# Mixer D's gates in two halves: one beside the mixers, one among the output projections

## The edit

The uz steps move in the plan. Groups 0 and 1 (run ("uz", 0) of the weights) go beside mixers C and D: a third stream, which gives the gates of a block once the last d3 of that block has been put into the plan. Groups 2 and 3 (run ("uz", 1)) go into the passage: those of block 0 ahead of it, those of block tb + 1 among the projections of block tb. The first two loads of x of a passage behind an odd layer (steps xload) are issued at the start of that odd layer and no longer behind its gates. What a uz step does is not changed.

```diff
@@ -288,6 +290,7 @@
         self.slot = {}
         self.stored = {}
         self.same = {}
+        self.vdone = {}
 
     def turn(self, name):
         self.turns[name] = self.turns.get(name, -1) + 1
@@ -356,12 +359,15 @@
 
 def plan_passage(P, L):
 
+
     outs = [gen_out(P, L, tb) for tb in range(NTB)]
-    for tb in range(2):
+    gates = [gen_uz(P, L, tb, 1) if L % 2 else None for tb in range(NTB)] + [None]
+    for tb in range(2 if L % 2 == 0 else 0):
         P.step("xload", L=L, tb=tb)
+    alongside((2, gates[0]))
     for tb in range(NTB):
-        for _ in range(9 if tb == 0 else 5):
-            next(outs[tb], None)
+        n = 9 if tb == 0 else 5
+        alongside((n, islice(outs[tb], n)), (2, gates[tb + 1]))
         if tb == 0 and L % 2 == 0:
             P.step("oddload", L=L + 1)
         if tb + 1 < NTB:
@@ -572,7 +578,9 @@
         P.give(d["slot"])
     yield P.step("d1", d=d)
     yield P.step("d2", d=d)
-    yield P.step("d3", d=d, ps=P.bank())
+    st = P.step("d3", d=d, ps=P.bank())
+    P.vdone[L] = P.vdone.get(L, 0) + 1
+    yield st
 
 
 def gen_mixC(P, L, g, tb, s):
@@ -608,16 +616,29 @@
 
 def plan_odd(P, L):
     P.step("odd", L=L, ps=P.bank())
+    for tb in range(2):
+        P.step("xload", L=L, tb=tb)
     chunks = [(tb, tb * 4 + j) for tb in range(NTB) for j in range(TBS[tb][1] // 128)]
     d1 = windowed([later(gen_d1, P, L, tb, c) for tb, c in chunks], 3)
     mc = windowed([later(gen_mixC, P, L, g, tb, (g * NTB + tb) % 2) for g in range(4) for tb in range(NTB)], 2)
-    alongside((17 * 4, d1), (20 * 3, mc))
+    alongside((17 * 4, d1), (20 * 3, mc), (50, gen_uz_behind(P, L)))
+
+
+def gen_uz(P, L, tb, q):
+
+    for g in (2 * q, 2 * q + 1):
+        yield P.step("uz", L=L, g=g, tb=tb, slot=P.slot[L, ("uz", q)], ps=[P.bank(), P.bank()],
+                     uz=[P.turn("uz0"), P.turn("uz1")], last=tb == NTB - 1 and g % 2 == 1)
+        if tb == NTB - 1 and g % 2 == 1:
+            P.give(P.slot[L, ("uz", q)])
+
+
+def gen_uz_behind(P, L):
+
     for tb in range(NTB):
-        for g in range(4):
-            P.step("uz", L=L, g=g, tb=tb, slot=P.slot[L, ("uz", g // 2)], ps=[P.bank(), P.bank()], uz=[P.turn("uz0"), P.turn("uz1")],
-                   last=tb == NTB - 1 and g % 2 == 1)
-            if tb == NTB - 1 and g % 2 == 1:
-                P.give(P.slot[L, ("uz", g // 2)])
+        while P.vdone.get(L, 0) < 4 * tb + TBS[tb][1] // 128:
+            yield True
+        yield from gen_uz(P, L, tb, 0)
 
 
 def make_plan():
```

More of the change, by code:

```diff
@@ L1 @@
+from itertools import islice
 import numpy as np
```

## The computation

```python
p, c_z, u, v, d_z = split(h @ w_in)                 # five parts of 512 columns
# mixer C: causal pooling, windows 2/4/8/16, one per group of 128
y_c = einsum('btgc,gcd->btgd', pooled, pool_w) * pool_scale * silu(c_z)
# mixer D: v normalised, then mixed over time inside chunks of 128
vn = layernorm(v) * v_ln_g + v_ln_b
mixed = einsum('gts,bnsgc->bntgc', tril(spatial_w), chunks(vn)) + spatial_b
y_d = u * mixed * silu(d_z)                         # the gates
out = concatenate([y_c, y_d]) @ w_out               # residual: x = x + out
```

## The kernel as it stood

| | |
|---|---|
| time before, median of 3 | 2859.88 us (2822.01 to 2863.68) |
| the profiled execution | 2817.34 us, span of its slowest core 2816.3 us |
| spans of the 8 cores in it | 2787.5 to 2816.3 us, granted TensorE clock 0.800 to 0.809 |
| TensorE busy | 1885.2 us, 67% of the span |
| VectorE busy | 1361.8 us, 48% |
| ScalarE busy | 1230.5 us, 44% |
| ScalarE table loads | 82, of 1.283 us |
| gates of the first odd layer | from 1298.7 us to about 1358 us |
| gates of the second odd layer | from 2661.5 us to about 2722.7 us |

### Profiler output for the unedited kernel

One profiled execution on the slowest core, in us unless ns is written; L12 is line 12 of the kernel. 1 busy time (PEld: TensorE's weight loads), 2 busy tenths in 40 slices (PEclk: granted clock), 3 DMA queues, 4 the chain that ended last, 5 costly groups with the idle time before them and its releaser, 6 DMA issues.

```text
span 2816.3 us, 57525 instructions; the slowest of 8 cores (2787.5 to 2816.3 us)
## 1 busy us (share of the span) xinstructions
PE 1885.2 (67%) x20264; PEld 1010.2 (36%) x20264; DVE 1361.8 (48%) x2633; ACT 1230.5 (44%) x2567; POOL 370.9 (13%) x466
## 2 busy tenths in 40 slices
PE   1467567666666748867966666775776675786697
PEld 0133334333343433323423334442433343332343
DVE  1554554444445425665454554444444552466645
ACT  2554445435544523553244455453544553246313
POOL 0111221112112100000001221122112210000000
PEclk9887778667877779978987777876777776898798
DMA  7100000100000136216450000011000012641415
GB/s 176 25 2 2 16 2 13 36 24 2 1 17 2 32 97 225 47 23 98 120 134 1 1 2 17 2 34 37 2 2 17 2 19 53 207 124 20 57 45 194
DMA packets 80235, 135.45 MB, mean 48 GB/s; under 512 B 23504, under 2 KB 35024, under 8 KB 76368
## 3 DMA queue, kind: packets, MB, share of 16 engines
q1 hardware_dynamic: 73904, 94.79, 11.1%
q0 software_dynamic: 6048, 36.98, 7.9%
HBM read 126.69 MB, written 42.04 MB: 60 GB/s over the span
## 4 chain that ended last, share of the span: by engine, by line
PE 49%; ACT 15%; issue 15%; DVE 13%; DMA 7%; DVEq 1%; ACTq 0%; POOL 0%; SPq 0%; POOLq 0%
PE p L661 33%; ACT L977 3%; DMA work<-xT 2%; ACT work L977 2%; ACT work L967 2%; PE p L918 2%; DMA work<-xd 1%; DVE hT L1236 1%; PE p L754 1%; PE p L700 1%; PE p L765 1%; DVE work L1518 1%; DMA ws<-w_even 1%; ACT work L988 1%; DMA spool_s<-spool 1%
## 5 line engine op out<-in xcount | busy, mean ns | idle before, releaser
L661 PE MATMUL p<-hT,ws 128*128 128x512 bf16 (+2 forms) x4176 | 943.9, 392 | 17.3 <-DMA ws<-w_even 15.1
L661 PEld LDWEIGHTS p<-hT,ws 128*128 128x128 bf16 x4176 | 429.4, 114 | 457.7 <-issue 191.5
L700 PE MATMUL p<-work,cb 128*128 128x512 bf16 (+1 forms) x80 | 39.4, 492 | 304.7 <-DVE work L1313 170.2
L988 ACT ACTIVATE work<-work 128x512 bf16<-128x512 f32 (+1 forms) x200 | 105.1, 559 | 253.1 <-PE px L677 109.9
L1208 DVE SCALAR_TENSOR_TENSOR work<-p,der,work 128x512 f32<-128x512 f32 (+1 forms) x130 | 87.2, 670 | 230.3 <-ACT work L967 201.0
L1620 POOL TENSOR_TENSOR Hp<-Hsum,eend 128x128 f32<-128x128 f32 x128 | 64.2, 502 | 802.4 <-DVE Hsum L1361 794.6
L661 PE MATMUL p<-yTa,ws 128*128 128x512 bf16 (+1 forms) x640 | 150.6, 359 | 16.0 <-DVE work L1245 15.9
L1245 DVE TENSOR_TENSOR work<-work,p 128x512 f32<-128x512 f32 (+1 forms) x160 | 89.5, 602 | 146.3 <-DMA work<-xd 74.4
L661 PE MATMUL p<-yTb,ws 128*128 128x512 bf16 (+1 forms) x640 | 149.3, 357 | 0.0
L1322 DVE TENSOR_TENSOR work<-p,cb 128x512 bf16<-128x512 f32 (+1 forms) x144 | 91.2, 652 | 87.7 <-PE p L712 87.5
L700 PEld LDWEIGHTS p<-work,cb 128*128 128x128 bf16 x80 | 8.2, 102 | 321.1 <-issue 321.1
(11 more groups left out here) (192 smaller groups left out, 3682.6 us busy)
## 6 DMA issues: line engine op xcount, KB each, us to landing
xd<-work SPq DMA_DIRECT2D x96, 256.0 KB, 5.7
work<-xd SPq DMA_DIRECT2D x12, 2048.0 KB, 12.2
work<-xT SPq DMA_DIRECT2D x8, 2048.0 KB, 11.6
ws<-w_even POOLq DMA_DIRECT2D x14, 1024.0 KB, 8.2
ws<-w_odd POOLq DMA_DIRECT2D x14, 1024.0 KB, 12.3
yT<-work SPq DMA_DIRECT2D x32, 256.0 KB, 2.2
ws<-w_even POOLq DMA_DIRECT2D x8, 768.0 KB, 8.9
Hs<-swkv SPq DMA_DIRECT2D x8, 512.0 KB, 4.8
```

Of the source, the lines that this page charges most:

```text
L661: ins = mm(M.ps[ps[0]][:, cols], lhsT=M.WS[slot[0]][:, w0 + k * 128:w0 + (k + 1) * 128], rhs=src(k, sl), start=k == 0, stop=k == 7)
L700: mm(M.ps[s["ps"][0]][:, 0:n], lhsT=M.blk64, rhs=M.b[int(s["b"][0][1])][:, 0:n], start=True, stop=True).then_inc(*B.on("pe_proj", ("ps",) ...
L988: A(out=M.b[k % 2][:, 0:n], in_=M.xb[tb % 2][:, k, 0:n], func=AF.Square).then_inc(*B.on("act_norm", ("sq",) + s["b"]))
```

## On the chip

The kernel now needs 0.52% more time.

The kernel got slower. Its median is 2849.26 us (2841.9 to 2936.16, 20 runs) against 2829.56 us (2822.01 to 2909.41, 20 runs) for the kernel before, which was run again beside it. The ratio is 1.0052 with a 95% interval of 1.0026 to 1.0077, so about 15 us are lost; it leaves out executions in which one die ran disturbed. I read from the stages where time goes, and from the ratios how much.

The account below looks back on a forecast made before the run. Mixer stage bound by a chain between VectorE and ScalarE, gate stage by TensorE alone; 18 + 2 - 1 = 19 us per odd layer, 38 us in all, gave 2822 us, range 2772 to 2858 us.

Parts of the forecast that it names:

- Half of the gates, 30 us of matmuls, into the mixer stage: Mixer stage, per odd layer: about 30 us of TensorE work moves in, lengthening it 12 us, so 18 us gained.
- VectorE's share: Mixer stage: half the gate stage's 23.65 us of VectorE work, about 12 us, joins the engine carrying the chain.
- The other half into the output stage: Among the output projections: 30 us of gate work moves in, with 2 us given back per odd layer.
- The next weights' shorter lead: Output weights, needed about 7 us after the mixers instead of 60, cost 1 to 2 us per odd layer.
- The strongest way to a slower kernel: Gates wait on VectorE, mixer stage grows 30 us, output weights land 12 us later per layer: about 2884 us.

## Review

### Why the prediction was wrong

The prediction was 38 us faster (2822 us from 2859.88 us), by 18 us per odd layer in the mixers, 2 us in the output stage (the passage), less 1 us for late weights. Measured were some 15 us slower by the ratio of 1.0052, 2849.26 us against 2829.56 us for the kernel before in as many runs. That 2849.26 us lies within the range given, 2772 to 2858 us, is luck: the 2859.88 us from which I counted were the median of three executions and 30 us above the median of 20, and 38 us off the latter would have been some 2792 us.

The main cause: the gates (mixer D's projections with their SiLU and multiplies) were put where TensorE was busy anyway, so on balance none of its idle time was filled, in neither stage, and each half brought waits of its own. Taking them out made the gate stage 48.6 us shorter per odd layer; the mixer stage grew by 31 us, from 154.6 to 185.3 us, and the output stage by 30 us, from 89.5 to 119.4 us. TensorE's idle time in the first mixer stage was 50.8 us before and 53.1 us after. What shows the cause for the mixers is the run in which six of the seven gates of that stage were split and put elsewhere, the matmuls ahead of a step that TensorE waits for and the rest behind it: with the same work the stage took 168.4 us in place of 185.3 us, and the kernel was faster than before, at a ratio of 0.9938 (0.9913 to 0.9962). Of these 17 us some 10 were idle time of TensorE, and 6.5 came with a higher granted clock (0.90 in place of 0.85) for the same matmuls. In the output stage idle time grew too, from 13.5 to 20.4 us in the first odd layer of the slowest core.

- **Half of the gates, 30 us of matmuls, into the mixer stage, where TensorE has 58 idle us, for 12 us of lengthening.** This is the step that failed. It held an amount of work against an amount of idle time and didn't ask where either stands. Of the 58 us, 50.8 lie in the stage itself: one gap of 17.06 us behind a load of the pooling state, and the others of 0.5 to 7 us ahead of certain steps, while the plan puts most gates behind other projections. The two gates that came ahead of the large gap held up the projections that the issue of that load hangs on: it was issued 11.1 us later, and the gap stayed at 16.70 us. The lengthening of the stage was 31 us. With the gates' matmuls alone in those places it was 22 to 24 us, for seven gates of 3.5 us each (the gate stage's 59.3 us are 17 such units: 16 large gates, and 4 small ones of about a quarter). So they cost nearly all of their time.
- **VectorE's share.** I counted 12 us of its work as the price. With the gates' SiLU and multiplies alone in their places, the stage grew by 10 to 13 us: that size was right. The error was to take it for the whole, as if the matmuls came free with it. Matmuls alone and work alone add up to 32 to 36 us, a little over the 31 us of both.
- **The other half into the output stage, with 2 us given back.** Wrong in sign. That stage got six large gates and two small ones, 6 x 3.5 + 2 x 0.9 = 23 us of matmuls, and grew by 29 to 30 us. With this half of the change alone it grew as much, and the kernel was slower at a ratio of 1.0028 (1.0004 to 1.0053). I had read rightly that the waits for the norm's squares keep their place (8.7 us before, 9.5 us after), but missed that the gates of a block now stand right ahead of the projections that need them: TensorE waits 6.0 us in all for their last multiply, 1.6 to 2.0 us at a large block. Matmuls and these waits make up the 29 us.
- **The next weights' shorter lead, 1 to 2 us.** It cost nothing that shows: no wait of TensorE for a weight buffer, with a median landing of 11.7 us.
- **The strongest way to a slower kernel** had the mixers grow by the full 30 us, which they did, and weights late by 12 us, which they were not. Its mechanism, gates waiting for their turn on VectorE, was in part the other way round: VectorE waited 26.0 us for the gates' matmuls in the first mixer stage. The kernel stayed within 2% of before, to which I had given 0.66, but for no reason of mine.

The Trainium skill, in "Perfetto Trace Analysis", section Optimization Strategy, says that where the busiest engine changes between regimes "performance may be improved by interleaving those regimes". This case agrees only with half of it: interleaved by counts of steps it lost 0.5%, and with six gates of each mixer stage nearer to the gaps it won 0.6%. The Trainium skill, in "PSUM — Partial Sum Buffer", section Engine vs sequencer instructions, has the queues of ScalarE and VectorE as strict first in, first out, and TensorE's matmuls starting and completing in program order. The trace agrees: with the change VectorE stood 7.53 us at a gate's multiply, with pooling sums behind it that needed no gate.

What stays open: what a gate inside the gap of 17.06 us would bring, as all four v chunks of block 0 were through TensorE 18 us before it began and no run put one there, behind what issues the load; whether it is the place of the matmuls or that of the work behind them that made the faster run fast; why the gates of the output stage, put among the norm's matmuls, shorten that stage by 5.9 us in one layer and 1.5 us in the other and the kernel not at all; and how the 12 us per odd layer in the profiled executions go with the 15 us in all by the ratios, of which only a part is that the profiled execution of before was a quick one (2817.34 us, against 2822.01 us for the quickest of 20 timed).

### What to carry to other kernels

Idle time of an engine is only worth what can be put into a particular gap: list the gaps with their starts and releasers, strike those that lie ahead of the moved work's inputs, and price the rest at the smaller of gap and piece. Ask what a gap waits for as well: a piece put ahead of that only moves the gap, as it did here with the one of 17 us. When engines run one shared list, put a piece's matmuls right ahead of the step that waits, and what other engines do with their result behind that step; spreading pieces evenly by count puts them at busy places as easily. And do not let a piece's result be needed by the very next step: the 1.6 to 2.0 us for which TensorE waited for the multiplies came back at one large block after the other.

### What the runs showed of the hardware

A switch of ScalarE's table cost only the load itself: behind each of the 177 loads of this execution the next activation started 1.29 us after the load did. In the passage of the change ScalarE alternates between SiLU and the norm's functions, and its timeline shows the load between two activations:

```profile
1436.84 0.63 ACT L998 ACTIVATE work<-work 128x512 f32<-128x512 f32 x1
1437.49 1.28 ACT L1194 ACT_TABLE_LOAD   x1
1438.78 0.28 ACT L1194 ACTIVATE work<-p 128x128 f32<-128x128 f32 x1
```

From the end of one activation (1437.47 us) to the start of the next there are 1.31 us. The Trainium skill, in "ScalarE: Activation LUTs", section What ACT_TABLE_LOAD costs, gives the load 1283 ns, as seen here, and a drain of about 1380 ns on top, 2.66 us in all, which these lines don't show. The change brought twelve more loads, 165 to 177 over all lines of the program, 15.4 us of ScalarE over the kernel; the 82 of the table of before, 88 with the change, are those of its costliest line alone.
